# Token-major scan outputs, and score maxima ahead of the probability scalings, in a hybrid trunk step

## The chip, the core and the metric

The kernel runs on one core of a Trainium2 chip. The metric is device time in microseconds for one launch. TensorE is PE in the profile, with its weight loads as PEld; VectorE is DVE, ScalarE is ACT, GpSimd is POOL, and SyncE (SP) issues the transfers.

## The reference, cut to what matters

Two decoder layers for a prompt of 512 tokens and 8 sample tokens. In each layer two branches read one projection of the same normalised input: gated DeltaNet (4 heads, state 128 x 128, chunks of 64 tokens) and differential attention (4 heads). For the prompt:

```python
def step(S, xs):                       # DeltaNet, scanned over 8 chunks
    v_new = val_c - kcd_c @ S
    o = qd_c @ S + attn_c @ v_new
    S = S * dl_c + kd_c.T @ v_new
# attention, per head and block of 128 queries
attn = softmax(q1 @ k1.T * scale + bias) - lam * softmax(q2 @ k2.T * scale + bias)
o = attn @ v
```

## The kernel before, in words

Most of the time goes to dense products with fp32 operands split into a high and a low part. Between them, once per layer, stands the mixer loop that the change edits. It interleaves by hand three jobs over NI = 16 items, one item per head h and query block q (i = 4h + q):

- the attention: scores, maxima, exponentials, probabilities, transposes, output of a head;
- the DeltaNet scan over chunks n = 0 to 7: new values at even i, state at odd i, output of chunk n at i = 2n + 2;
- the sample tokens' attention, whose value pages arrive by DMA and are read in small products (`value`, L942), one or two behind an item.

Each engine has its own loop with its own order, and each runs its instructions in that order. Semaphore counters ("tracks": a list of step names each, such as `a_dve`, L389, and `d_pe`, L364) tie them. In step i:

- PE (loop at L1097): `att_out` of a finished head when i is 6, 10 or 14 (L989); the transposes of item i-2, `att_tr` (through `tr`, L712); the scan part (`scan_new`, L1003 and L1007, or `scan_state`, L1017); at even i `scan_out` (L1030 and L1033); at i % 4 == 1 the head's values turned by `att_tok` (L712); the scores of item i (`att_scores`, L971); value pages (L942).
- DVE (loop at L2104): the scan part (`scan_new`, or `scan_state` with the state S at L2034 or L1660 and its scaled copy Sd); then `att_probs` of item i-1 (L2012 to L2017: reciprocal, scaling, combination); then `att_max` of item i (L2004 adds the bias and takes the maximum, L2007 scales it).
- ACT (loop at L1450): copies out of PSUM (transposes, turned values, scan outputs), then `att_exp` of item i, two exponentials with sums. All through one helper, L1231.

The waits that matter are these. `att_tr` of item i-2 waits for `att_probs` of that item. The scores of item i wait for `att_max` of item i-1, which frees their banks. `att_max` of item i waits for its scores and for the transposes of item i-2, which free the buffer `sc`. `att_exp` waits for `att_max`, and `att_probs` for `att_exp`.

Scan outputs are feature-major before: a chunk's output stands in PSUM as 128 features by 64 tokens, and one copy of ACT per two chunks puts it in `U`. Behind the loop, ACT splits the gate weights (`hi`), DVE forms their low part and the low part of the normalised input (`Hl`, L2122), PE multiplies the last head's output (`att_out`, `sample_out`), and the gate products (L664) begin. SP issues the value pages as `value` frees their buffers (L413), and the next weights behind the last transposes (L427).

Of the kernel before, what the change touches and what calls it, by code (L numbers as in the profile page):

```python
# [8 lines left out]
ACT = mybir.ActivationFunctionType  # L9
# [5 lines left out]
P = 128  # L15
# [7 lines left out]
H = 4  # L23
# [28 lines left out]
CH = 64  # L52
# [89 lines left out]
def hybrid_trunk(nc, A, O):  # L142
    ctx = ExitStack()
    with ctx:
# [54 lines left out]
        U = mix.sb("U", [P, NU, T])  # L199
# [131 lines left out]
        def track(name, steps, iters=1, bias=0):  # L331
            return Track(sem(name), steps.split(), iters, bias)
# [27 lines left out]
        def per(steps, *of):  # L360
# [1 line left out]

        lv = " ".join(f"w{l}0 w{l}1 t{l}0 u{l}0 t{l}1 u{l}1" for l in levels[:-1])
        d_pe = track("d_pe", "e0 qk0 x00 x01 kt0 vt0 kt1 vt1 e1 qk1 x10 kt2 vt2 x11 kt3 vt3 u00 t00 u01 t01 "  # L364
                     + lv + " w50 w51 u50 u51 kc0 kc1 vn0 ds0 " + " ".join(f"vn{n}" + (f" o{n // 2 - 1}" if n % 2 == 0 else "") + f" ds{n}" for n in range(1, 8)) + " o3")
        d_dve = track("d_dve", "z0 lb0 at0 nt0 qd00 z1 qd01 ke0 kd0 ke1 kd1 lb1 at1 nt1 qd10 qd11 ke2 kd2 ke3 kd3 t00 t01 "
                      + " ".join(f"t{l}0 t{l}1" for l in levels[:-1]) + " kc0 kc1 " + " ".join(f"vn{n} s{n} sd{n}" for n in range(7)) + " vn7 s7")
        d_act = track("d_act", "l0 x00 x01 vt0 vt1 l1 x10 x11 vt2 vt3 u00 u01 "
                      + " ".join(f"w{l}0 w{l}1 u{l}0 u{l}1" for l in levels) + " o0 o1 o2 o3")
        d_pool = track("d_pool", " ".join(f"m{l}0 m{l}1" for l in range(LV)))  # L370
        s_pe = track("s_pe", " ".join(f"q{b} r{b} t{b} o{b}0 o{b}1 o{b}2 o{b}3" for b in range(2)))
        s_dve = track("s_dve", "cols " + " ".join(f"z{b} q{b} u{b} x{b} m{b} o{b}0 o{b}1 o{b}2 o{b}3" for b in range(2)))
# [7 lines left out]
        def item(i):  # L380
            return f"{i // 4}{i % 4}"
# [4 lines left out]
                    + (f" {tok}{i // 4}" if i < NI and i % 4 == 1 and i > 1 else "") + (f" {now}{item(i)}" if i < NI else ""))  # L386

        a_pe = track("a_pe", "vt0" + "".join(stage(i, "at", "vt", "score", "out") for i in range(NI + 2)) + " out3")
        a_dve = track("a_dve", " ".join((f"attn{item(i - 1)} " if i else "") + (f"max{item(i)}" if i < NI else "") for i in range(NI + 1)))  # L389
        a_act = track("a_act", "vt0" + "".join(stage(i, "at", "vt", "exp", "out") for i in range(NI + 2)) + " out3")  # L390
        a_pool = track("a_pool", " ".join(f"b{h}" for h in range(H)))
        n_act = track("n_act", " ".join(f"rt{k - 1} sq{k} yh{k - 1}" if k else "sq0" for k in range(8)) + " rt7 yh7")
# [173 lines left out]
        def part(b):  # L566
            return slice(CH * b, CH * (b + 1))

        def cell(x, h):
            return slice((2 * x + h // 2) * CH, (2 * x + h // 2 + 1) * CH)  # L570

        def turn(h):
            return 2 * (h % 2) + h // 2

        def wide(y, h):
            return slice((2 * y + h // 2) * P, (2 * y + h // 2 + 1) * P)
# [26 lines left out]
        def _(pe):  # L603
# [116 lines left out]
            for L in range(DEPTH):  # L720
# [254 lines left out]
                def att_tr(h, q):  # L975
                    pe.wait_ge(a_dve.sem, a_dve.at(f"attn{h}{q}", L))
                    pe.wait_ge(a_act.sem, a_act.at(f"at{h}{q - 1}" if q else f"vt{h}", L))
                    for t in range(q + 1):
                        last = tr(ps[:, 6, t * P:(t + 1) * P], sc[:, q % 2, 0, t * P:(t + 1) * P])
                    last.then_inc(a_pe.on(f"at{h}{q}", L), 1)  # L980

                def att_out(h):
                    pe.wait_ge(a_act.sem, a_act.at(f"at{h}3", L))
                    if h:
                        pe.wait_ge(a_act.sem, a_act.at(f"out{h - 1}", L))
                    else:
                        pe.wait_ge(q_dve.sem, q_dve.at("pz", L))
                    for t in range(4):
                        last = nc.tensor.matmul(ps[:, 7, t * P:SEQ], vtok[:, h % 2, t * P:(t + 1) * P], aT[:, t, t * P:SEQ],  # L989
                                                start=t == 0, stop=t == 3)  # L990
                    last.then_inc(a_pe.on(f"out{h}", L), 1)
# [18 lines left out]

                def scan_state(n):
                    pe.wait_ge(d_dve.sem, d_dve.at(f"vn{n}", L))
                    if n % 2 == 0 and n:
                        pe.wait_ge(d_act.sem, d_act.at(f"o{n // 2 - 1}", L))
                    for h in range(H):
                        b = part(h % 2)
                        last = nc.tensor.matmul(ps[:, 1 + h % 2, wide(0, h)], Kd[b, n // 2, wide(n % 2, h)], vn[b, n % 2, wide(0, h)],  # L1017
                                                start=True, stop=True)
                    last.then_inc(d_pe.on(f"ds{n}", L), 1)

                def scan_out(n):
                    G, x, y = n // 4, n % 4, n % 2

                    def out(h):
                        return ps[:, 1 + h % 2, 256 + h // 2 * P + CH * y:256 + h // 2 * P + CH * (y + 1)]

                    for a in range(2):
                        if n:
                            for h in (2 * a, 2 * a + 1):
                                nc.tensor.matmul(out(h), S[:, n % 2, turn(h), :], U[:, h, CH * n:CH * (n + 1)], start=True, stop=False)  # L1030
                        for h in (2 * a, 2 * a + 1):
                            b = part(h % 2)
                            last = nc.tensor.matmul(out(h), vn[b, n % 2, wide(0, h)], attnT[b, G, cell(x, h)], start=n == 0, stop=True)  # L1033
                    if y:
                        last.then_inc(d_pe.on(f"o{n // 2}", L), 1)

                decay(0)
                grams(0)
# [58 lines left out]
                for i in range(NI + 2):  # L1097
                    if i >= 6 and i % 4 == 2:
                        att_out((i - 6) // 4)
                    if i > 1:  # L1100
                        att_tr(*divmod(i - 2, 4))
                    if i < NI:
                        if i % 2:
                            scan_state(i // 2)
                        else:
                            scan_new(i // 2)
                    if i > 1 and i % 2 == 0 and i <= NI:
                        scan_out(i // 2 - 1)
                    if i < NI:
                        if i > 1 and i % 4 == 1:  # L1110
                            att_tok(i // 4)
                        att_scores(*divmod(i, 4))
                    for j in range(sum(VALUES[0:i]), sum(VALUES[0:i + 1])):
                        value(j)
# [114 lines left out]
        def _(act):  # L1229
            def A_(out, in_, func, **kw):  # L1230
                return nc.scalar.activation(out, in_, func, **kw)  # L1231
# [64 lines left out]
            for L in range(DEPTH):  # L1296
# [115 lines left out]
                def att_out(h):  # L1412
                    act.wait_ge(a_pe.sem, a_pe.at(f"out{h}", L))
                    A_(U[:, U_Q + h, 0:SEQ], ps[:, 7, :], ACT.Copy).then_inc(a_act.on(f"out{h}", L), 1)

                def scan_out(p):
                    act.wait_ge(d_pe.sem, d_pe.at(f"o{p}", L))
                    A_(U[:, 8:12, p * P:(p + 1) * P].rearrange("p (a r) c -> p r a c", r=2),
                       ps[:, 1:3, 256:512].rearrange("p r (a c) -> p r a c", a=2), ACT.Copy).then_inc(d_act.on(f"o{p}", L), 1)

                def normal(m):

# [27 lines left out]
                for i in range(NI + 2):  # L1450
                    if i >= 6 and i % 4 == 2:
                        att_out((i - 6) // 4)
                    if i > 1:
                        att_tr(*divmod(i - 2, 4))
                    if i > 1 and i % 4 == 0:
                        scan_out(i // 4 - 1)
                    if i < NI:
                        if i > 1 and i % 4 == 1:
                            att_tok(i // 4)
                        att_exp(*divmod(i, 4))  # L1460
                        if i in (9, 11, 13):
                            normal((i - 9) // 2)
                    elif i == NI:
                        act.wait_ge(q_pe.sem, q_pe.at("v12", L))
                        hi(L, B_GATE, 0, 26)
                        for m in range(3, 6):
                            normal(m)
                    else:
                        normal(6)
                        normal(7)  # L1470
# [185 lines left out]
        def _(dve):  # L1656
# [90 lines left out]
            for L in range(DEPTH):  # L1747
# [356 lines left out]
                for i in range(NI + 1):  # L2104
                    if i < NI:
                        if i % 2:
                            scan_state(i // 2)
                        else:
                            scan_new(i // 2)
                    if i:  # L2110
                        att_probs(*divmod(i - 1, 4))
                    if i < NI:
                        att_max(*divmod(i, 4))

                dve.wait_ge(q_pe.sem, q_pe.at("v13", L))
                dve.wait_ge(split_done, L * NB + (B_GATE + FREE))
                lo(L, B_GATE, 0)
                for m in range(KD):
                    dve.wait_ge(hg_done, L * KD + m + 1)
                    if m == 3:  # L2120
                        dve.wait_ge(d_pe.sem, d_pe.at("o3", L))
                    V.scalar_tensor_tensor(out=Hl[:, m, :], in0=X[:, m, :], scalar=gain(L, 1, m), in1=Hh[:, m, :].bitcast(F32),  # L2122
                                           op0=ALU.mult, op1=ALU.subtract).then_inc(hl_done, 1)
# [250 lines left out]
```

## Time and profile before

| | |
|---|---|
| median of 3 runs | 2741.34 us (2739.53 to 2742.1) |
| profiled execution | 2741.01 us, its span 2739.0 us |
| PE busy | 2691.5 us, 98% of the span |
| DVE, ACT, POOL busy | 49%, 37%, 9% |
| granted PE clock, mean | 0.997 |
| chain of waits by engine | PE 93%, DVE 3%, ACT 2% |

Busy PE is not PE at its peak, as ends of matmuls are modelled. In the chain of waits each piece is a start and a duration, followed back from the last instruction. In the timeline each row is a start, a duration, engine, line, operation, output<-input and a count; overlapping instructions of an engine start before the one ahead has ended. The mixer loop runs from 654 to 737 us in the first layer and from 2006 to 2090 us in the second.

### The profile page before, as it was taken

To read this page: it belongs to the slowest core of one execution; us is meant where nothing else is said; L and a number is where in the kernel's file an instruction comes from. 1 tells how busy PE (TensorE), PEld (TensorE's weight loads), DVE (VectorE), ACT (ScalarE), POOL (GpSimd) and SP (SyncE) were. 2 spreads that over 40 slices of the span, in tenths; PEclk is the share of its full clock that TensorE was granted. 3 is DMA by queue.
4 is the path that set the end of the run, shared out by engine and by line. 5 is a ranking of instruction groups with operands and counts; after the bars stand their busy time and mean duration, and the time that the engine had idled before them with its cause. 6 is when DMAs were issued, how large, how long until landed. Compare 5 with 4: busy or idle time off the path is not lost.

```text
span 2739.0 us, 56392 instructions
## 1 busy us (share of the span) xinstructions
PE 2691.5 (98%) x23844; PEld 2554.6 (93%) x23844; DVE 1352.1 (49%) x1684; ACT 1021.9 (37%) x1168; POOL 241.3 (9%) x150
## 2 busy tenths in 40 slices
PE   8999999999999999999999999999999999999997
PEld 8999999976699999999999999999657999999997
DVE  5333338655676533333653333567456655333336
ACT  5333223412553333332343332334236524333223
POOL 0111000331000011100001100013310000111000
PEclk9999999999999999999999999999999999999999
DMA  4222232277422222222322222322873222222221
GB/s 147 92 92 78 95 129 93 73 245 257 150 85 86 93 92 92 87 85 89 108 93 92 92 79 84 123 95 96 279 244 104 93 93 90 91 92 82 85 97 65
DMA packets 119534, 303.81 MB, mean 111 GB/s; under 512 B 14946, under 2 KB 25186, under 8 KB 118882
## 3 DMA queue, kind: packets, MB, share of 16 engines
q1 hardware_dynamic: 119394, 301.79, 32.3%
q8 instruction: 106, 1.74, 0.3%
q14 instruction: 34, 0.28, 0.0%
HBM read 290.30 MB, written 11.44 MB: 110 GB/s over the span
## 4 chain that ended last, share of the span: by engine, by line
PE 93%; DVE 3%; ACT 2%; DVEq 2%; issue 1%; DMA 0%; SPq 0%; ACTq 0%; POOLq 0%
PE ps L616 70%; PE ps L664 13%; PE ps L831 2%; PE ps L923 1%; PE ps L989 1%; ACT sc L1231 1%; PE ps L904 1%; PE ps L717 1%; PE ps L1129 1%; DVEq L1800 0%; PE ps L712 0%; PE ps L971 0%; DVEq L2006 0%; PE ps L942 0%; PE ps L735 0%
## 5 line engine op out<-in xcount | busy, mean ns | idle before, releaser
L616 PE MATMUL ps<-Hh,whi 128*128 128x260 f32 x3440 | 692.9, 283 | 12.1 <-DVE Hl L1726 10.6
L616 PE MATMUL ps<-Hl,whi 128*128 128x260 f32 x3440 | 691.0, 282 | 0.0
L616 PE MATMUL ps<-Hh,wlo 128*128 128x260 f32 x3440 | 690.0, 282 | 0.0
L1231 ACT ACTIVATE whi<-raw 128x2048 fp32r<-128x2048 f32 (+2 forms) x225 | 396.0, 1760 | 780.6 <-PE ps L616 671.0
L1660 DVE TENSOR_TENSOR wlo<-raw,whi 128x2048 fp32r<-128x2048 f32 (+2 forms) x213 | 444.1, 2085 | 292.3 <-ACT whi L1231 292.2
L616 PEld LDWEIGHTS ps<-Hh,whi 128*128 128x128 f32 x3440 | 529.1, 189 | 13.3 <-issue 11.5
L616 PEld LDWEIGHTS ps<-Hl,whi 128*128 128x128 f32 x3440 | 531.1, 189 | 0.0
L616 PEld LDWEIGHTS ps<-Hh,wlo 128*128 128x128 f32 x3440 | 530.2, 189 | 0.0
L1231 ACT ACT_TABLE_LOAD x163 | 209.1, 1283 | 306.3 <-PE ps L616 233.4
L1660 DVE TENSOR_TENSOR ta<-ps,R 128x520 f32<-128x520 f32 x88 | 61.6, 700 | 475.8 <-PE ps L616 474.7
L616 PE MATMUL ps<-Gh,whi 128*128 128x260 f32 x1408 | 283.7, 283 | 0.0
L616 PE MATMUL ps<-Gh,wlo 128*128 128x260 f32 x1408 | 283.4, 282 | 0.0
L616 PE MATMUL ps<-Gl,whi 128*128 128x260 f32 x1408 | 282.7, 282 | 0.0
L1601 POOL TENSOR_TENSOR Gl<-tb,Gh 128x520 f32 x88 | 115.4, 1311 | 1596.8 <-ACT Gh L1231 1596.8
L616 PEld LDWEIGHTS ps<-Gl,whi 128*128 128x128 f32 x1408 | 217.2, 188 | 0.0
L616 PEld LDWEIGHTS ps<-Gh,whi 128*128 128x128 f32 x1408 | 216.8, 188 | 0.0
L616 PEld LDWEIGHTS ps<-Gh,wlo 128*128 128x128 f32 x1408 | 216.7, 188 | 0.0
L664 PE MATMUL ps<-Hh,whi 128*128 128x260 f32 x1024 | 212.8, 289 | 0.3 <-DVE U L1660 0.2
L664 PE MATMUL ps<-Hh,wlo 128*128 128x260 f32 x1024 | 206.2, 283 | 0.0
L664 PE MATMUL ps<-Hl,whi 128*128 128x260 f32 x1024 | 205.9, 283 | 0.0
L664 PEld LDWEIGHTS ps<-Hh,whi 128*128 128x128 f32 x1024 | 159.7, 189 | 4.5 <-issue 2.9
L664 PEld LDWEIGHTS ps<-Hh,wlo 128*128 128x128 f32 x1024 | 157.7, 188 | 0.0
(280 smaller groups left out, 2907.2 us busy)
## 6 DMA issues: line engine op xcount, KB each, us to landing
raw<-in_ffn_up SPq DMA_DIRECT2D x176, 512.0 KB, 4.3
raw<-in_ffn_down SPq DMA_DIRECT2D x128, 352.0 KB, 3.1
kb<-in_cache_k SPq DMA_DIRECT2D x128, 256.0 KB, 3.7
kb<-in_cache_v SPq DMA_DIRECT2D x128, 256.0 KB, 3.9
raw<-in_w_in SPq DMA_DIRECT2D x56, 512.0 KB, 4.5
raw<-in_w_gate SPq DMA_DIRECT2D x32, 512.0 KB, 4.8
raw<-in_w_ab SPq DMA_DIRECT2D x16, 512.0 KB, 4.5
raw<-in_w_o SPq DMA_DIRECT2D x16, 512.0 KB, 4.5
```

Source lines behind the costliest of these rows:

```text
L616: last = nc.tensor.matmul(ps[:, bank + 2 * m + c, 0:HT], w, x[:, k0 + k, c * HT:(c + 1) * HT], start=starts and k == 0 and n == 0, stop=st ...
L664: last = nc.tensor.matmul(ps[:, 2 * m + c, 0:HT], w, x[:, k, c * HT:(c + 1) * HT], start=k == 0 and t == 0, stop=k == KD - 1 and t == 2)
L717: return nc.tensor.matmul(out, in_, CC[0:rows, C_ID:C_ID + rows], start=True, stop=True)
L831: last = nc.tensor.matmul(ps[part(h % 2), bank, cell(x, h)], lhs[part(h % 2), cell(x, h)], rhs(part(h % 2), cell(x, h)), start=x == 0 and ...
L904: nc.tensor.matmul(ps[:, 3, :], bkm[:, s, :], Uz[:, :, :].rearrange("p h c -> p (h c)"), start=True, stop=True).then_inc(s_pe.on(f"o{b}{s} ...
L923: last = nc.tensor.matmul(ps[32 * h:32 * h + 32, 6, :].rearrange("p (g k) -> p g k", g=4), qz[:, s * P + 32 * h:s * P + 32 * h + 32], kb[t ...
L989: last = nc.tensor.matmul(ps[:, 7, t * P:SEQ], vtok[:, h % 2, t * P:(t + 1) * P], aT[:, t, t * P:SEQ], start=t == 0, stop=t == 3)
L1129: last = nc.tensor.matmul(ps[:, 4 + 2 * (k % 2) + c, 0:HT], ones, tb[:, k % 2, c * HT:(c + 1) * HT], start=True, stop=True)
L1231: return nc.scalar.activation(out, in_, func, **kw)
L1601: nc.gpsimd.tensor_tensor(col(Gl, 2 * i + p), tb[:, p, :], col(Gh, 2 * i + p).bitcast(F32), ALU.subtract).then_inc(gl_done, 1)
L1660: return V.tensor_tensor(out, a_, b_, op)
```

## The change

The scan output of chunk n is formed token-major (64 tokens by 128 features), with the operands of `scan_out` in exchanged roles; ACT copies it to a free part of `Vt` (`scan_copy`, 8 per layer); PE turns two chunks at once by four transposes into bank 7 (`scan_turn`, at i = 5, 9, 13, 17); ACT copies the result to `U`. Bank 7 is shared with `att_out`, whose wait moves. DVE's loop takes `att_max` of item i ahead of `att_probs` of item i-1. The first chunk of `Hl` waits for the last turning. Cut to its core (the step lists of `d_pe` and `d_act` gain c0 to c7 in the places that the loops show):

```diff
-        a_dve = track("a_dve", " ".join((f"attn{item(i - 1)} " if i else "") + (f"max{item(i)}" if i < NI else "") for i in range(NI + 1)))
+        a_dve = track("a_dve", " ".join((f"max{item(i)}" if i < NI else "") + (f" attn{item(i - 1)}" if i else "") for i in range(NI + 1)))
...
                 def att_out(h):
                     pe.wait_ge(a_act.sem, a_act.at(f"at{h}3", L))
-                    if h:
-                        pe.wait_ge(a_act.sem, a_act.at(f"out{h - 1}", L))
-                    else:
-                        pe.wait_ge(q_dve.sem, q_dve.at("pz", L))
+                    pe.wait_ge(d_act.sem, d_act.at(f"o{h}", L))
...
                 def scan_state(n):
                     pe.wait_ge(d_dve.sem, d_dve.at(f"vn{n}", L))
-                    if n % 2 == 0 and n:
-                        pe.wait_ge(d_act.sem, d_act.at(f"o{n // 2 - 1}", L))
+                    if n:
+                        pe.wait_ge(d_act.sem, d_act.at(f"c{n - 1}", L))
...
                     def out(h):
-                        return ps[:, 1 + h % 2, 256 + h // 2 * P + CH * y:256 + h // 2 * P + CH * (y + 1)]
+                        return ps[part(h % 2), 1 + y, 256 + h // 2 * P:256 + (h // 2 + 1) * P]
...
-                                nc.tensor.matmul(out(h), S[:, n % 2, turn(h), :], U[:, h, CH * n:CH * (n + 1)], start=True, stop=False)
+                                nc.tensor.matmul(out(h), U[:, h, CH * n:CH * (n + 1)], S[:, n % 2, turn(h), :], start=True, stop=False)
...
-                            last = nc.tensor.matmul(out(h), vn[b, n % 2, wide(0, h)], attnT[b, G, cell(x, h)], start=n == 0, stop=True)
-                    if y:
-                        last.then_inc(d_pe.on(f"o{n // 2}", L), 1)
+                            last = nc.tensor.matmul(out(h), attnT[b, G, cell(x, h)], vn[b, n % 2, wide(0, h)], start=n == 0, stop=True)
+                    last.then_inc(d_pe.on(f"c{n}", L), 1)
+
+                def scan_turn(p):
+                    pe.wait_ge(d_act.sem, d_act.at(f"c{2 * p + 1}", L))
+                    if p:
+                        pe.wait_ge(a_act.sem, a_act.at(f"out{p - 1}", L))
+                    else:
+                        pe.wait_ge(q_dve.sem, q_dve.at("pz", L))
+                    for t in range(4):
+                        last = tr(ps[:, 7, t * P:(t + 1) * P], Vt[:, 0, t * P:(t + 1) * P])
+                    last.then_inc(d_pe.on(f"o{p}", L), 1)
...
                     if i > 1:
                         att_tr(*divmod(i - 2, 4))
+                    if i > 1 and i % 4 == 1:
+                        scan_turn(i // 4 - 1)
...
+                def scan_copy(n):
+                    act.wait_ge(d_pe.sem, d_pe.at(f"c{n}", L))
+                    A_(Vt[:, 0, n % 2 * 256:(n % 2 + 1) * 256], ps[:, 1 + n % 2, 256:512], ACT.Copy).then_inc(d_act.on(f"c{n}", L), 1)
+
                 def scan_out(p):
                     act.wait_ge(d_pe.sem, d_pe.at(f"o{p}", L))
-                    A_(U[:, 8:12, p * P:(p + 1) * P].rearrange("p (a r) c -> p r a c", r=2),
-                       ps[:, 1:3, 256:512].rearrange("p r (a c) -> p r a c", a=2), ACT.Copy).then_inc(d_act.on(f"o{p}", L), 1)
+                    A_(U[:, 8:12, p * P:(p + 1) * P].rearrange("p h (y t) -> p h y t", y=2),
+                       ps[:, 7, :].rearrange("p (y h t) -> p h y t", y=2, h=H), ACT.Copy).then_inc(d_act.on(f"o{p}", L), 1)
...
-                    if i > 1 and i % 4 == 0:
+                    if i > 1 and i % 2 == 0:
+                        scan_copy(i // 2 - 1)
+                    elif i > 1 and i % 4 == 1:
                         scan_out(i // 4 - 1)
...
+                    if i < NI:
+                        att_max(*divmod(i, 4))
                     if i:
                         att_probs(*divmod(i - 1, 4))
-                    if i < NI:
-                        att_max(*divmod(i, 4))
...
-                    if m == 3:
+                    if m == 0:
                         dve.wait_ge(d_pe.sem, d_pe.at("o3", L))
```

## Rows read from the trace of the kernel before

**Rows 1.** Busy time by stretch: steady head, whole loop, loop of layer 2.

```profile
core 0: us, PE busy (x) PEld busy (x) DVE busy (x) ACT busy (x) POOL busy (x), PEclk, DMA share, GB/s
690.48:709.95 19.47, 19.00 (x151) 10.46 (x151) 12.04 (x42) 8.37 (x25) 0.07 (x1) 1.00 0.65 211
654.00:737.26 83.26, 75.59 (x583) 41.13 (x582) 52.90 (x174) 37.80 (x102) 3.40 (x3) 0.98 0.57 190
2007.00:2090.21 83.21, 75.28 (x585) 40.74 (x582) 52.96 (x173) 37.81 (x102) 3.12 (x2) 0.98 0.57 190
```

**Rows 2.** Chain of waits, 694 to 704 us: start, us, engine, line, count.

```profile
694.21 0.66 PE ps L712 x4
694.87 0.63 PE ps L971 x4
695.50 2.35 PE ps L989 x8
...
697.96 0.37 PE ps L1003 x4
698.33 0.37 PE ps L1007 x4
...
699.43 0.59 PE ps L1030 x4
700.02 0.37 PE ps L1033 x4
...
701.35 0.70 PE ps L971 x4
702.05 0.99 PE ps L942 x8
...
703.41 0.67 PE ps L1017 x8
```

**Rows 3.** Timeline, DVE, 667 to 677 us: maxima, scalings and state of the steps.

```profile
667.88 0.68 DVE L2004 CUSTOM_DVE_ANT_0 sc<-bias,ps 128x512 f32<-128x512 f32 x1
...
669.26 0.17 DVE L2007 TENSOR_SCALAR nm<-mx 128x2 f32<-128x2 f32 x1
...
671.02 0.17 DVE L2012 RECIPROCAL rc<-sm 128x2 f32<-128x2 f32 x1 [0.50 <-ACT sc L1231]
...
671.89 0.75 DVE L2017 SCALAR_TENSOR_TENSOR sc<-sc,rc 128x512 f32<-128x512 f32 x1
...
672.55 0.28 DVE L2004 CUSTOM_DVE_ANT_0 sc<-bias,ps 128x128 f32<-128x128 f32 x1
...
673.13 0.17 DVE L2007 TENSOR_SCALAR nm<-mx 128x2 f32<-128x2 f32 x1
...
674.51 0.69 DVE L1660 TENSOR_TENSOR S<-Sd,ps 128x512 f32<-128x512 f32 x1 [1.21 <-PE ps L1017]
...
675.89 0.16 DVE L2012 RECIPROCAL rc<-sm 128x2 f32<-128x2 f32 x1
...
676.56 0.35 DVE L2017 SCALAR_TENSOR_TENSOR sc<-sc,rc 128x128 f32<-128x128 f32 x1
```

**Rows 4.** Timeline, first steps: end of the first item's scalings, and PE behind it.

```profile
659.61 0.35 DVE L2017 SCALAR_TENSOR_TENSOR sc<-sc,rc 128x128 f32<-128x128 f32 x1
...
660.02 0.33 PE L712 MATMUL ps<-CC,sc 128*128 128x128 f32 x1 [0.83 <-DVE sc L2017]
```

**Rows 5.** Timeline, end of the loop: gate weights on ACT, last scalings on DVE.

```profile
729.76 1.90 ACT L1231 ACTIVATE whi<-raw 128x2048 fp32r<-128x2048 f32 x1
729.91 0.75 DVE L2017 SCALAR_TENSOR_TENSOR sc<-sc,rc 128x512 f32<-128x512 f32 x1
```

**Rows 6.** Groups by line and form, 655 to 737 us: copies of ACT out of PSUM.

```profile
L1231 ACT ACTIVATE U<-ps 128x512 f32<-128x512 f32 x8 | 4.7, 586 | 2.1 <-PE ps L1033 1.3 <-PE ps L989 0.8
...
L1231 ACT ACTIVATE aT<-ps 128x256 f32<-128x256 f32 x4 | 1.4, 360 | 0.0
```

**Rows 7.** Busy time by stretch: a slow-clock stretch, and one with gaps on PE.

```profile
655.00:656.00 1.00, 1.00 (x8) 0.00 (x0) 0.23 (x3) 0.60 (x3) 0.00 (x0) 0.50 1.01 291
730.00:735.00 5.00, 2.60 (x14) 1.06 (x15) 3.87 (x4) 5.00 (x7) 0.00 (x0) 1.00 0.47 155
```

More of the change, by code:

```diff
@@ L364, in hybrid_trunk @@
         d_pe = track("d_pe", "e0 qk0 x00 x01 kt0 vt0 kt1 vt1 e1 qk1 x10 kt2 vt2 x11 kt3 vt3 u00 t00 u01 t01 "
-                     + lv + " w50 w51 u50 u51 kc0 kc1 vn0 ds0 " + " ".join(f"vn{n}" + (f" o{n // 2 - 1}" if n % 2 == 0 else "") + f" ds{n}" for n in range(1, 8)) + " o3")
+                     + lv + " w50 w51 u50 u51 kc0 kc1 vn0 ds0 " + " ".join(f"vn{n} c{n - 1}" + (f" o{n // 2 - 1}" if n % 2 == 0 else "") + f" ds{n}" for n in range(1, 8)) + " c7 o3")
         d_dve = track("d_dve", "z0 lb0 at0 nt0 qd00 z1 qd01 ke0 kd0 ke1 kd1 lb1 at1 nt1 qd10 qd11 ke2 kd2 ke3 kd3 t00 t01 "
@@ L368, in hybrid_trunk @@
         d_act = track("d_act", "l0 x00 x01 vt0 vt1 l1 x10 x11 vt2 vt3 u00 u01 "
-                      + " ".join(f"w{l}0 w{l}1 u{l}0 u{l}1" for l in levels) + " o0 o1 o2 o3")
+                      + " ".join(f"w{l}0 w{l}1 u{l}0 u{l}1" for l in levels) + " " + " ".join(f"c{2 * p} c{2 * p + 1} o{p}" for p in range(4)))
         d_pool = track("d_pool", " ".join(f"m{l}0 m{l}1" for l in range(LV)))
```

## Prediction

> **What bounds the kernel now.** The first thing to read is the share by engine (table above): PE is busy nearly all the time, so a change counts only where it lengthens or shortens what PE waits for. The edit touches only the mixer loop, so next come the windows. The loop takes 83.26 us in layer 1 and 83.21 in layer 2, and PE is busy for 75.6 and 75.3 of them [rows 1]. A steady head, four items, takes 19.47 us with PE busy for 19.00 [rows 1]. The reader should see that PE is almost the bound here: 0.5 us a head and some 7.7 us a layer are all that better order alone could win.
>
> Then the chain of waits over one head [rows 2]: it lies on PE through `att_tok`, scores, `att_out`, `scan_new`, `scan_out` and the value pages, and only then passes to DVE and ACT. Last comes the timeline of DVE [rows 3], which shows why PE can stay busy. `att_probs` of one item ends (671.89 + 0.75), `att_max` of the next follows at once (672.55), and while DVE does that maximum, and ACT the exponential after it, PE already turns the finished probabilities and runs the scan of the next step. DVE's cycle (maximum, exponential, scaling, maximum) and PE's list run beside each other.
>
> **The change, part by part.**
>
> *DVE's order.* After the change DVE in step i does the scan part, `att_max` of i, `att_probs` of i-1. Follow the waits. PE begins step i+1 with `att_tr` of item i-1, which waits for `att_probs` of i-1; that is now the last work of DVE's step i. Behind this wait stand, in PE's order, the scan part, `scan_out`, the scores of i+1 and the value pages. DVE's next maximum needs those scores, and its next scaling comes after that maximum. So a step becomes a ring: PE transposes, scan, scan output, scores; then DVE maximum and scaling; then PE again. Nothing of PE's list but the value pages and `att_out` stands beside the maximum and the scaling, and of DVE's work only the scan part stands beside PE. The wait for the exponential, which the new order takes off DVE (671.02 less 669.26 and 0.17 in the step of rows 3), is paid back with more: the exponential of i now has a whole step of time.
>
> One turn of four steps (one head), in us:
>
> - transposes of 1 to 4 blocks: 0.33 for one [rows 4], 0.66 for four [rows 2], evenly spaced, so 2 x (0.33 + 0.66) = 1.98;
> - two `scan_new`, each two fours of L1003 and two of L1007 at 0.37 [rows 2]: 2 x 1.48 = 2.96;
> - two `scan_out` in the new form, 2 x 1.48 = 2.96 (below);
> - scores at the two even steps: 0.70 at q = 2 [rows 2], and 0.5 taken for q = 0 with a third of its columns (0.63 at q = 1): 1.2. At the odd steps the state ends later than the scores and counts instead;
> - `scan_turn` once: four transposes, 0.66;
> - at the two odd steps `scan_state` 0.67 on PE [rows 2], then S and Sd on DVE, 1.38 from 674.51 to 675.89 [rows 3]: 4.10;
> - handovers: 0.06 from DVE to PE (659.96 to 660.02) [rows 4], taken for the way back too, eight a head: 0.48;
> - `att_max`: 1.55 at q = 3 (667.88 to 669.26 + 0.17), 0.75 at q = 0 [rows 3]; the other two lie between, so 2 x 2.30 = 4.60;
> - `att_probs`: 1.62 at q = 3 (671.02 to 671.89 + 0.75), 1.02 at q = 0 (675.89 to 676.56 + 0.35) [rows 3]: 5.28;
> - less 0.2, since DVE begins an instruction some 0.1 before the listed end of the one ahead (672.55 against 672.64).
>
> The sum is 24.0 us a head, against 19.47. `att_out` (2.35) and the value pages (0.99 each) [rows 2] lie in the gap in which DVE does maximum and scaling, some 2.3 us; `att_out` just fits behind q = 1. If that cover fails, it costs a few tenths a head.
>
> *Scan outputs token-major.* `scan_out` before is two fours of L1030 at 0.59 and two of L1033 at 0.37: 1.92. The new one puts 64 tokens in the stationary role and streams 128 features. Those are the shapes of `scan_new`, which the trace has at 0.37 for either four [rows 2], so 1.48, 0.44 less for each of seven chunks (chunk 0 has no state part): -3.1 a layer. The four `scan_turn` give back 2.6. The Trainium skill, "TensorE: Matmul & The Clock Gate", section "Step-by-step: what each phase is for", says that a matmul's time is its streamed columns, and by that rule the exchange, which doubles them from 64 to 128, would make a chunk cost 3.84 and the total rise by another 33 us. The row speaks against it: with 64 stationary columns two heads land on different halves of the partitions, and four such matmuls take 0.37. I go by the row, and give the rule no chance of its own above 1 in 100.
>
> *Copies of ACT.* Eight `scan_copy` a layer at 0.36 and four copies to `U` at 0.59, as before [rows 6]. ACT is busy 8.4 of 19.5 us a head [rows 1], and every copy but the last of each kind is wanted a step later: hidden by ACT's gaps. If that cover were gone, 1.4 us a head would join the ring. The turning also gives `att_tok` its wait for the copy of the last transposes for nothing.
>
> *Edges.* Before, the first scalings end at 659.96 [rows 4]; now the first maximum of q = 1 (about 1.0) goes ahead of them: 660.9. From there to the scalings of item 14 are the 14 steps 2 to 15, 3.5 heads: 84.0, less 0.9 (chunk 0) and 0.7 (no Sd after the last state), ending at 743.3. Then PE: 0.06 + 0.55 (three blocks) + 1.48 (the last `scan_out`), handover and `scan_copy` 0.42, and ACT's `hi` of the gate weights starts at 745.8. Before it starts at 729.76 [rows 5], just as the last scalings run (730.66 now, near 745.2 then). From `hi` to the gate products the order is as before, except that the last copy to `U` (0.59) now stands between the last transposes and `att_out`, which follows it: +16.0 + 0.6 = 16.6 a layer.
>
> *Moved waits.* SP's page loads follow the pages' use, later by as much, with a DMA share of 0.65 in a steady head [rows 1]; the weights behind the last transposes and POOL's bias have the same distance to their use as before. The wait of `Hl` at m = 0 is over when the last turning is done, which is before ACT's `hi` and DVE's low part are: nothing; if not, under 1 us. All of these together I take at zero.
>
> The sum: 2 x 16.6 = 33 us on the profiled execution's 2741.0 gives 2774. The median of the runs stands 0.3 higher, so 2774 for it too.
>
> **The rivals.**
>
> *The tensor engine's clock falls.* The ring leaves PE idle about 1.3 us in each step. The trace has one stretch of this loop at the lower clock, 0.50 at 655 us [rows 7], after PE had only thin products behind waits on DVE. Against it: at 730 to 735 PE is busy for 2.6 of 5 us and the clock stays at 1.00 [rows 7], and the new loop would have PE busy for about 79%. The price if it happens: PE's part of the ring is 11.1 us a head, and at half the clock up to as much again, 39 a layer at the worst; for a quarter of the loop, +20 in all, 2794; throughout, near 2850. The skill's same page (section "HAM oscillation — how this bites in real kernels") warns that a tensor engine that pauses often goes back to the lower clock. By that rule the time would be in this rival's range; the row at 730 us does not bear it out. Chance 0.07.
>
> *Faster: PE remains the bound.* The mechanism would be that `att_probs` of i-1 is early enough anyway, since its exponential no longer stands in DVE's way, so that PE never waits at `att_tr`. It decides at one place, PE's first wait in each step: if the scaling ends before PE has done value pages and `att_out`, the ring does not close. Then a layer gains 3.1 - 2.6 on PE and some of its 7.7 idle us: at best 8.2 a layer, 2725, likelier half, 2733. For it: PE idles little now. Against it: pages fill 1 us, maximum and scaling 2.3 on average, and half the steps have no `att_out`. Chance 0.06.
>
> *No change.* DVE's order does little in effect, since the maximum waits for scores that PE gives late in either order, and the saved and added PE work cancel (-0.5 a layer): 2740. For that, PE would have to start step i+1 before the scaling, and its first instruction there forbids it. Chance 0.03.
>
> **How the numbers follow.** The forecast has 0.84. The handovers and the overlap on DVE are uncertain by about 0.1 at 16 places a head, in part against each other: about 0.8 a head, 6 us in all; the edges 3 a layer; the cover of `att_out` and the copies, if it fails, up to +10. So 2759 to 2790 for this case. The 8 in 10 range reaches a little into the clock's case: 2757 to 2796. A difference over 0.2%, about 5.5 us, is what a measurement of this kernel can tell. Slower: 0.84 + 0.07 = 0.91; within: 0.03; faster: 0.06.
>
> **What would show it.** A steady head should take about 24 us with PE busy near 19; `att_tr` (L712) should wait for the scalings in nearly every step, where now few do; the maximum should follow the scores with DVE idle before it, and the scaling follow the maximum with no wait for ACT. The new `scan_out` should show 0.37 for each four. Wrong would be the forecast if PE showed no idle time ahead of the transposes, if a head stayed under 20 us, or if the granted clock in the loop fell.

## The result and the profile after

The changed kernel takes 2785.84 us (median of 5 runs, 2780.63 to 2789.77) against 2740.19 us (median of 5 runs of the kernel before): a ratio of 1.0168, 95% interval 1.0157 to 1.0179. That is 46 us slower. The profiled execution took 2784.71 us with a span of 2782.8.

From the page after: busy time by engine, the granted clock in 40 slices, and the shares of the chain of waits.

```profile
PE 2709.9 (97%) x23876; PEld 2555.2 (92%) x23876; DVE 1354.5 (49%) x1684; ACT 1030.4 (37%) x1184; POOL 241.3 (9%) x150
...
PEclk9999999999999999999999999999989999999998
...
PE 93%; DVE 4%; DVEq 2%; ACT 1%; issue 1%; DMA 0%; SPq 0%; POOLq 0%; ACTq 0%
```

At this distance one sees almost nothing: DVE's part of the chain grows from 3% to 4%. The windows say where the time is (columns as in [rows 1]; a steady head, and the loop of either layer from its first product to the first gate product):

```profile
679.67:703.24 23.57, 18.67 (x154) 9.44 (x155) 12.38 (x42) 8.88 (x25) 1.56 (x1) 1.00 0.60 214
651.00:756.93 105.93, 84.01 (x605) 41.33 (x602) 54.70 (x176) 42.06 (x110) 3.73 (x3) 0.89 0.45 151
2025.91:2134.02 108.11, 87.49 (x606) 43.46 (x606) 54.92 (x176) 42.05 (x110) 3.12 (x2) 0.85 0.44 146
```

A steady head takes 23.57 us where it took 19.47, with PE busy for 18.67 of them instead of 19.00. The loops are 22.3 and 24.1 us longer, measured from the first product (650.82 to 756.93 against 653.49 to 737.26; 108.1 against 84.0). The spans differ by 43.8, since this execution reached the loop 2.6 us sooner, a difference that stands already at the very first products. And PE's mean clock in the loops fell from 0.98 to 0.89 and 0.85.

Two steps (q = 3, then q = 0) in the chain of waits after; L712 is `att_tr`, L1014 `scan_state`, L1000 and L1004 `scan_new`, L1027 and L1030 `scan_out`, L971 the scores, L2018 and L2021 the maximum, L2031 the end of the scaling:

```profile
691.30 0.44 PE ps L712 x2
691.74 0.67 PE ps L1014 x8
692.43 0.69 DVE S L1674
...
694.51 0.60 DVE sc L2018
695.19 0.17 DVE nm L2021
...
696.43 0.63 DVE sc L2031
697.11 0.55 PE ps L712 x3
697.65 0.36 PE ps L1000 x4
...
699.12 0.22 PE ps L1027 x4
699.34 0.37 PE ps L1030 x4
...
700.44 0.45 PE ps L971 x4
700.91 0.29 DVE sc L2018
...
701.49 0.17 DVE nm L2021
...
702.43 0.76 DVE sc L2031
703.24 1.09 PE ps L712 x8
```

The reader should see the ring: PE's transposes begin 0.05 us after the scaling has ended, the maximum begins 0.02 us after the scores, and no piece of ACT stands between. In [rows 3] an exponential stood between maximum and scaling. The waits of the loop tell the same (us in total, times, longest). After:

```profile
PE ps L712 <- DVE sc L2031: 20.8, 12, 2.9
DVE sc L2018 <- PE ps L971: 12.8, 9, 2.2
DVE rc L2026 <- ACT sc L1239: 0.3, 1, 0.3
```

and before:

```profile
PE ps L712 <- DVE sc L2017: 3.9, 7, 1.4
DVE rc L2012 <- ACT sc L1231: 3.9, 5, 1.6
DVE sc L2004 <- PE ps L971: 3.1, 3, 1.1
```

The wait for ACT is gone, 3.6 us a layer. In its place PE waits 16.9 us more for DVE's scalings, and DVE's maxima wait 9.7 us more for PE's scores.

The rest is the clock. Windows after, four stretches of layer 1, then the window of one piece of the chain in the second of them, and that piece:

```profile
660.00:665.00 5.00, 5.00 (x28) 1.81 (x26) 1.55 (x7) 0.38 (x1) 0.00 (x0) 0.50 0.61 214
...
670.00:675.00 5.00, 3.00 (x23) 1.62 (x21) 1.78 (x7) 2.01 (x5) 1.56 (x1) 0.72 0.81 265
...
725.00:730.00 5.00, 3.55 (x20) 2.91 (x20) 1.99 (x4) 1.98 (x6) 0.00 (x0) 0.68 0.00 2
...
740.00:745.00 5.00, 4.47 (x22) 1.51 (x22) 2.44 (x9) 0.70 (x2) 0.00 (x0) 0.66 0.19 54
```

```profile
672.86:673.48 0.62, 0.62 (x7) 0.29 (x7) 0.00 (x0) 0.49 (x1) 0.00 (x0) 0.50 0.83 311
```

```profile
672.86 0.62 PE ps L1000 x4
```

At 0.50 four products of `scan_new` take 0.62 us instead of 0.36, and they are on the ring, so the difference is paid in full. Not every gap brings the lower clock: the steady head above has waits of the same kind and ran at 1.00. What decides between the two is not shown here.

### The profile page after: what moved, and what is told of

The parts are those of the page before. It is cut to its first block, busy times and chain, and to the rows that moved or that the text cites. A ratio compares the mean times of both kernels' runs of the same rounds, so it can differ in the third digit from the quotient of the medians.

```text
span 2782.8 us, 56488 instructions
## 1 busy us (share of the span) xinstructions
PE 2709.9 (97%) x23876; PEld 2555.2 (92%) x23876; DVE 1354.5 (49%) x1684; ACT 1030.4 (37%) x1184; POOL 241.3 (9%) x150
## 4 chain that ended last, share of the span: by engine, by line
PE 93%; DVE 4%; DVEq 2%; ACT 1%; issue 1%; DMA 0%; SPq 0%; POOLq 0%; ACTq 0%
PE ps L616 69%; PE ps L664 12%; PE ps L831 2%; PE ps L923 1%; PE ps L712 1%; PE ps L971 1%; PE ps L986 1%; DVE sc L2018 1%; PE ps L904 1%; PE ps L717 1%; DVE sc L2031 1%; PE ps L1137 1%; PE ps L1000 1%; PE ps L1030 0%; DVEq L1814 0%
```

## The experiments

The theory: DVE's order closes a ring through PE's step, which costs some 33 us, and the idling that it brings lets PE's clock fall, which costs the remaining 13. The rivals: the token-major outputs carry a good part of the loss; or the clock falls because of their narrower products.

**Token-major outputs alone** (e1_tokens): the changed kernel with DVE's order put back.

```diff
-                    if i < NI:
-                        att_max(*divmod(i, 4))
                     if i:
                         att_probs(*divmod(i - 1, 4))
+                    if i < NI:
+                        att_max(*divmod(i, 4))
```

> Token-major scan outputs alone; DVE's order as before. Theory (the whole loss is the ring that DVE's order closes, plus a clock that falls because PE idles in it): 2736 to 2744 us, granted clock 0.997, a steady head near 19.0 to 19.5 us. Rival 1 (the turning, its copies and handovers carry a good part of the loss): 2760 or more. Rival 2 (the clock falls because of the narrower matmuls and the added transposes, not because of idling): 2745 to 2755, granted clock under 0.994.

Measured: 2737.93 us against 2739.88, ratio 0.9993 (0.9984 to 1.0002), clock 0.997. `att_out` of two heads in its chain of waits, 19.02 us apart:

```profile
672.08 2.35 PE ps L986 x8
...
691.10 2.35 PE ps L986 x8
```

So this half of the change costs nothing that can be measured, and a steady head gets 0.45 us shorter. Both rivals fall: the loss is absent, and the new products run with the clock at 0.997.

**DVE's order alone** (e2_order): the kernel before with the exchange above made the other way round, and `a_dve` with it.

> Maxima ahead of the scalings alone; scan outputs feature-major as before. Theory (ring plus idling): 2780 to 2795 us, a steady head at full clock 24 to 24.5 us (0.9 more for the old scan outputs, 0.7 less for no turning), granted clock 0.986 to 0.991. Rival 1 (token-major carries a good part): under 2760. Rival 2 (clock falls through the new matmuls): 2771 to 2777 with the clock at 0.997.

Measured: 2791.88 us, ratio 1.0192 (1.0176 to 1.0207), clock 0.985, just under the range expected. A head at full clock, by the transposes at q = 3 in the chain of waits, takes 24.07 us:

```profile
697.19 0.44 PE ps L712 x2
...
721.26 0.44 PE ps L712 x2
```

The whole loss, and the fall of the clock with it, comes from the order of two calls on DVE. With token-major outputs it is even smaller, by some 6 us (2791.88 against 2785.84, not measured side by side).

**PE kept busy in the ring's gaps** (e3_fill): the changed kernel with products that add zeros, behind the scores and value pages of a step.

```diff
+        FILL = (0, 2, 2, 1, 2, 0, 2, 1, 2, 0, 2, 1, 4, 0, 4, 3, 0, 0)
...
                         value(j)
+                    for _ in range(FILL[i]):
+                        nc.tensor.matmul(ps[:, 3, 0:256].rearrange("p (s c) -> p s c", s=NSEQ), ident,
+                                         Pz[:, 0, :].rearrange("p (s c) -> p s c", c=36)[:, :, 4:36], start=False, stop=False, skip_group_check=True)
```

> The changed kernel, with 26 filler products a layer on PE (128x128 by 256 columns, an identity times zeros, added to a bank whose sum they leave as it is), one to four in the gap behind the scores of the steps that have one. The results are the same. Theory (the 13 us beyond the ring come from the clock, and the clock falls because PE idles): 2768 to 2776 us, granted clock 0.994 or more, no stretch of the loop at 0.5. Rival (the clock falls for another reason, or the 13 us are not the clock's): 2781 or more; if the filler stands in the way of the ring itself, also more.

Measured: 2775.56 us, ratio 1.0128 (1.0112 to 1.0143), clock 0.994. Windows of its loops (two stretches of layer 1, one of layer 2, then each whole loop), and the transposes that begin two q = 1 steps in its chain:

```profile
660.00:670.00 10.00, 8.95 (x71) 3.84 (x71) 5.50 (x17) 3.07 (x11) 0.00 (x0) 1.00 0.78 248
670.00:680.00 10.00, 8.31 (x74) 4.78 (x71) 4.32 (x17) 4.32 (x12) 1.56 (x1) 1.00 0.89 300
...
2042.00:2052.00 10.00, 10.00 (x66) 5.53 (x67) 2.61 (x11) 2.84 (x8) 0.00 (x0) 0.66 0.96 327
...
653.12:754.03 100.91, 90.36 (x657) 47.78 (x658) 56.37 (x178) 41.94 (x110) 3.90 (x3) 0.97 0.48 159
2022.23:2125.66 103.43, 93.30 (x658) 49.29 (x658) 56.45 (x178) 42.38 (x110) 3.91 (x3) 0.93 0.49 155
```

```profile
678.26 1.09 PE ps L713 x8
...
701.82 1.09 PE ps L713 x8
```

More work on PE made the kernel 10 us faster, and it is the loops that got shorter: 100.9 and 103.4 us instead of 106.1 and 108.1. The head keeps its 23.56 us, so the filler leaves the ring as it was; what went is most of the low clock in the loops. This splits the 46 us: some 10 for the clock that the filler gave back, some 36 for the rest (2775.56 less 2739.88). The rest is not the ring alone, because some low clock is left, which the expectation had excluded: at the two ends of layer 1's loop (0.79 and 0.69), and in layer 2 in the middle too (0.66 above). An estimate from the means: at half clock the changed kernel's loops spent some 56 us, these 21, those before 7. If 35 us less are worth 10, the 14 that are left beyond the kernel before are worth another 4. That makes some 14 us for the clock and 32 for the ring.

**The ring taken apart on PE** (e4_scan_first): the changed kernel, DVE's new order kept, PE's step reordered.

```diff
-                    if i > 1:
-                        att_tr(*divmod(i - 2, 4))
                     if i > 1 and i % 4 == 1:
                         scan_turn(i // 4 - 1)
...
                     if i > 1 and i % 2 == 0 and i <= NI:
                         scan_out(i // 2 - 1)
+                    if i > 1:
+                        att_tr(*divmod(i - 2, 4))
```

(The last scan output waits for the last state in addition.)

> The changed kernel, with PE's step in another order: the scan part and the scan output come ahead of the transposes of item i-2 (the last scan output waits for the last state). DVE's order stays as changed. Theory (the loss is the ring through PE's step): the ring now holds only transposes, att_tok, scores, maximum and scaling, some 15.7 us a head, less than PE's own work of 18.9, so PE bounds again: 2735 to 2748 us, clock 0.996 or more. Rival (taking the maxima first costs on DVE whatever PE does): 2765 or more.

Measured: 2749.13 us, ratio 1.0037 (1.0023 to 1.005), clock 0.995. Four fifths of the loss are gone with no change on DVE, which shows that most of the loss was the ring and not the order as such. The time is a little above what was expected: the ring is shorter but not harmless. From its chain of waits, and PE's waits for DVE and ACT in the head that it shows:

```profile
674.27 2.35 PE ps L986 x8
...
684.52 1.85 PE ps L942 x16
...
689.16 0.48 PE ps L712 x3
...
692.44 0.67 PE ps L712 x4
...
695.07 2.35 PE ps L986 x8
```

```profile
PE ps L712 <- DVE sc L2033: 0.9, 1, 0.9
...
PE ps L712 <- ACT aT L1241: 0.7, 1, 0.7
```

A head takes 20.80 us, with PE busy for 19.10. Behind the scores of q = 3 two value pages (1.85) and the next scan part and output now stand ahead of the transposes and the next scores, so that stretch is as long as PE's list. PE still waits 0.9 us for the scaling at q = 2. At q = 1 it waits 0.7 us more, since `att_tok` follows at once on the late transposes and needs ACT's copy of them.

**Three tries to gain on the token-major kernel** with DVE's old order: PE's scan part first (e5), DVE's state update behind the maximum at odd items (e6), and both (e7). The edit of e5 is that of e4. That of e6, which has the wait of the last scan output too:

```diff
-                    if i < NI:
-                        if i % 2:
-                            scan_state(i // 2)
-                        else:
-                            scan_new(i // 2)
+                    if i < NI and i % 2 == 0:
+                        scan_new(i // 2)
...
                         att_max(*divmod(i, 4))
+                    if i < NI and i % 2:
+                        scan_state(i // 2)
```

> Token-major outputs, DVE's order as before, and on PE the scan part ahead of the transposes of item i-2. Theory (with DVE's old order PE's own work, some 18.8 us of a head of 19.0, is what bounds): little left to win, 2733 to 2738 us, from 0.4 us a head where the state no longer waits behind two transposes. Rival (the order on PE still closes a ring or delays the probabilities): 2742 or more.

> Token-major outputs, PE's order as before; on DVE at odd items the state update comes behind the maximum instead of ahead of the scaling, so that it runs in the wait for the exponential. The chain of the token-major kernel has S and Sd (1.4 us) ahead of the scaling at q = 3. Theory (PE's own work bounds a steady head; only the last head, without value pages, can gain): 2731 to 2738 us. Rival (the later state stalls the next new values on PE): 2742 or more.

> Both reorderings of the two other runs on the token-major kernel. Theory (PE's own work bounds): 2730 to 2737 us, the best of the three by no more than 2 us. Rival (the state, late on DVE and early on PE, now stalls the next new values): 2742 or more.

Measured against 2739.92: 2740.43 (1.0004, 0.9995 to 1.0013), 2739.28 (0.9997, 0.9988 to 1.0006) and 2752.59 (1.0046, 1.0033 to 1.006). The first two are no different from the kernel before, a little above the numbers expected. The traces show that the orders win nothing: from `att_out` to `att_out` the first two heads take 19.65 and 19.16 us in e5, 19.50 and 19.26 in e6, and 19.02 and 19.03 in e1 without either. The third is a miss, with a time as the rival named for it would have. The rival's wait, of new values for the state, is there. From the waits of e7, and below it of e6:

```profile
PE ps L1000 <- DVE S L1676: 3.9, 3, 1.3
```

```profile
PE ps L1000 <- DVE S L1676: 3.1, 3, 1.1
```

But e6 has nearly the same wait and loses nothing, so the wait by itself does not make the 13 us. What the two reorderings do to each other is not shown.

No version here is measurably faster than the kernel before.

## Why the prediction was right, and where it fell short

Direction and main cause were right: the ring is there, and e2 and e4 show it. One thing came that the prediction itself had listed as a sign against it: the granted clock in the loop fell. By its own steps:

- **The ring.** 24.0 us a head were predicted, 23.57 measured at full clock. Its terms: the new `scan_out` takes 0.22 + 0.37 + 0.37 + 0.37 = 1.33 where 1.48 was taken, since its first four overlap the products ahead of them. Transposes and turning take 2.26 us of the chain where 2.64 was taken, the scores of the even steps 1.32 where 1.2 was; `scan_new` came out as read from [rows 2]. One term was missing: 0.36 in this head, the slower scaling of the last section. So the errors cancel in part, and the closeness of the sum owes something to luck.
- **Token-major outputs.** -0.5 us a layer was predicted for PE's work. Alone, they shorten a head by 0.45 us, some 1.6 a layer, and the kernel by nothing measurable. The Trainium skill's rule on streamed columns ("TensorE: Matmul & The Clock Gate", section "Step-by-step: what each phase is for") would have made this part 33 us dearer; the trace does not agree for pairs of 64-column products, as 0.37 for four of them shows.
- **What is hidden.** `att_out` nearly fits behind q = 1: it ends at 684.98, 0.2 us after the scaling (684.42 + 0.35), so in that step PE's own list is the path. ACT's copies never appear in a steady head, and `att_tok` no longer waits. At the end `att_out` follows the last copy to `U`, as predicted. From the chain after:

```profile
682.62 2.35 PE ps L986 x8
684.98 0.18 PE ps L712
```

- **The total.** 2774 was predicted and 2785.8 measured, inside the range, and even inside the 2759 to 2790 given for the case with no fall of the clock. That is luck: those margins were for handovers and covers. With most of the low clock gone (e3) it is 2775.6. So the missing 12 us are in the main one step: the clock was made a rival with a chance of 0.07, because at 730 us before PE was busy for 2.6 of 5 us with the clock at 1.00 [rows 7]. That one stretch was a poor witness: the new loop repeats such gaps in every step, and about a quarter of it ran at the lower clock (means of 0.89 and 0.85 are 22% and 30% at half). It should have been a term beside the ring, not an alternative to it. Its price was too high: +20 for a quarter of the loop, against the 10 that e3 gave back, or some 14 by the estimate there. The Trainium skill, "TensorE: Matmul & The Clock Gate", section "HAM oscillation — how this bites in real kernels", says that pauses bring the lower clock back. Here e2 (clock 0.985 with the pauses) and e3 (0.994 with them filled) agree, though the steady head kept 1.00.

## What to carry to other kernels

Before two operations on one engine change places, write down for each engine what its next step's first instruction waits for. If that becomes the last thing the other engine does in its step, two lists that ran side by side become one ring, and its length is the sum of both, less what still stands beside them. The order within the other engine's step is worth as much as the order that was changed: moving one call on PE gave back four fifths of the loss. And where a kernel near PE's bound gets waits in every step, count the lower clock as part of their price: here at least 10 of 46 us.

## What the runs showed that was not expected

Filler products that compute nothing made the changed kernel 10 us faster, by keeping the clock up in most of the loops.

And DVE's scaling takes longer while POOL runs. Timeline after: POOL's bias, the scaling beside it, and the same scaling one head later without it:

```profile
695.46 1.56 POOL L1663 TENSOR_SCALAR bias<-CM,CC 128x512 f32<-128x512 f32 x1 [23.48 <-DVE nm L2021]
...
695.58 0.77 DVE L2029 TENSOR_SCALAR sc<-sc,rc 128x384 f32<-128x384 f32 x1
```

```profile
719.15 0.41 DVE L2029 TENSOR_SCALAR sc<-sc,rc 128x384 f32<-128x384 f32 x1
```

0.77 against 0.41 us. In the four traces with DVE's new order (after, e2, e3, e4) this scaling took 0.77 or 0.78 us all 16 times that it began behind POOL's bias, and 0.41 the other 16 times. It happens in the two steps of a layer in which the maximum releases POOL and DVE goes straight on to the scaling; in the order before, that time was DVE's wait for ACT. Since the scaling is on the ring, this adds some 0.7 us a layer. That POOL is the cause was not tried by itself.
